# A decoder layer on eight cores: which projections stage one makes, and which follow in stage two

## The chip, the cores and the metric

One Trainium2 chip, eight cores, one program on all of them. A core takes 256 of the 2048 positions (and 16 rows of halo from its neighbour), reads all weights from HBM itself, and exchanges nothing. The time of a run is that of the slowest core, in microseconds; the time of a kernel is the median of its runs.

## The reference

All in float32; D = 1024, halves of 512. The pooling windows reach back over positions, so a core needs its halo for xa only.

```
mod = silu(c) @ w_ada + b_ada; shift, scale, gate = split(mod, 3)
h = layer_norm(x) * (1 + scale) + shift
xa, ga, u, v, gb = split(h @ w_in)             # five times 512 columns
ya = (windowed means of xa, 2/4/8/16, less xa) @ w_pool, per group * pool_scale * silu(ga)
yb = gelu(u) * (w_s @ layer_norm(gelu(v)) + b_s) * silu(gb)    # 128-position chunks, 4 heads
y = concat(ya, yb) @ w_out
out = layer_norm(2 ** 0.25 * x + gate * y) * ln_g + ln_b
```

## The kernel before, in words

The queue of each engine is written out by hand: what one engine issues first it does first, and semaphores order the engines. There is no planner.

**Precision.** TensorE multiplies in fp32r. Each operand is split: ScalarE copies the float32 to a rounded high part (L390 `high_a`, L400 `high_b`), VectorE subtracts to get the low part (L532 `low_a`, L537 `low_b`), and a product is three matmuls (L762 to L764). So a weight block goes DMA, ScalarE, VectorE, TensorE.

**Stage one** runs over the eight channel tiles k of h. For each, SyncE loads a 1 MB block of w_ada (L262) and 768 KB of w_a (L267), the columns of xa, v and u. VectorE sums the shift and scale columns (L558, a multiply with accumulation over w_ada), ScalarE and VectorE make h of the tile, high and low (L410, L416, L582), and TensorE adds the tile's products to eight PSUM banks: xa in banks 0 to 3 (272 columns, halo included), v in 4 and 5 (512 columns), u in 6 and 7 (256 columns each). w_a has 4 landing slots and 3 slots for its split parts.

**Stage two** runs over 16 units of w_b, 512 KB each: 4 of gb, 4 of ga, 4 of w_out for yb, 4 of w_out for ya, with 6 landing slots and 4 split slots; the last two units use the memory of h. TensorE does 24 matmuls of 256 columns for a gate unit; between them come the sum of w_sgu (L868) and the SGU product (L857). An output unit has five pieces of the output (`OUT_PIECES`): three of 512 columns, two of 256. The pooling product (L881) stands behind the first output unit. Units 12 to 15 and the held-back part of unit 11 (`LATE`) are done piece by piece, so that the pieces of the output become final one after the other.

**Around it.** GpSimd makes the pooled sums (L335 to L340), after all four groups of xa are copied (L467, L468). ScalarE: gelu of v and u, a table load for Silu (L477), normalisation of v (L484), silu of gb (L489) and ga (L498), y_high (L424). VectorE: statistics of v, `sgu_bias` (L608), gb times u (L601), `y_sgu` (L622, L629), `y_pool` (L637), `y_low` (L643), and eight column sums of w_ada for the output gate (`gate_of`, again L558), set between the splits. The tail (L652 to L676) multiplies each output piece with the gate, adds x, and normalises.

The vectors (c, b_ada, pool_scale, sgu_ln) come as one load of 44 columns on 128 partitions; ScalarE's first work on them is c_tanh (L431).

## Time and profile before

| | |
|---|---|
| median of two runs | 131.19 us (131.15 and 131.23) |
| the profiled execution | 130.52 us |
| its span, first to last instruction, slowest core | 128.8 us |
| spans of the eight cores | 126.6 to 128.8 us |
| mean granted clock of TensorE, cores 0 to 7 | 0.964, 0.967, 0.892, 0.893, 0.985, 0.976, 0.891, 0.894 |
| busy in the span | PE 104.5, DVE 102.9, ACT 61.2, POOL 30.7 us |
| HBM read | 30.27 MB, 243 GB/s over the span |

PE is TensorE, PEld its weight loads, DVE VectorE, ACT ScalarE, POOL GpSimd, SP SyncE. The profile is one execution, seen on the slowest core, core 2. Matmuls overlap in the rows, so what a matmul costs is read from the distance of their starts. A granted clock of 1.00 is 2.4 GHz.

In the section below, a timeline row is: start, duration, engine, line, operation, tiles and shapes, count, and in brackets the engine's idle time ahead of it with what ended it. A row of the windows gives, for each engine, busy us and the number of instructions, then the granted clock, the busy share of the DMA engines and their GB/s. A row of the groups gives busy us and the mean ns of one, then idle time and its releaser.

### The profile page before, as it was taken

Reading aid. Unit: us, or ns where it says so; the run is one execution under the profiler, and the core shown is the slowest. Engines: PE = TensorE matmul, PEld = TensorE weight load, DVE = VectorE, ACT = ScalarE, POOL = GpSimd, SP = SyncE. Lnnn points to the kernel's source line nnn. Section 1 sums busy time; section 2 is a strip of 40 time slices with the busy share of each in tenths; the row PEclk is TensorE's granted clock in tenths of the full one; section 3 lists DMA queues with packets and bytes.
Section 4 is the critical chain, followed back from the end, with each engine's and each line's share of the span. In section 5 each row is a group of like instructions: output and inputs, shape, how many; then the busy total and the mean of one; then the engine's idle time right before and its main releaser. Section 6 shows DMA issues by size and latency. Waiting matters only on the chain.

```text
span 128.8 us, 1739 instructions; the slowest of 8 cores (126.6 to 128.8 us)
## 1 busy us (share of the span) xinstructions
PE 104.5 (81%) x618; PEld 93.4 (73%) x618; DVE 102.9 (80%) x194; ACT 61.2 (48%) x102; POOL 30.7 (24%) x43
## 2 busy tenths in 40 slices
PE   0064699999695989949999999999899999999400
PEld 0044359999695978939997999999688877889400
DVE  0078799989778998978767569999999996697991
ACT  4029794570816617089966958002926803004010
POOL 2005100000000000000789999900000000018850
PEclk9999999999999999999888888888888888888875
DMA  3799999999999999959899999999969200000224
GB/s 60 215 321 327 307 337 310 311 323 350 340 322 321 340 324 301 330 189 280 101 338 332 341 341 327 358 333 298 350 252 369 83 0 0 8 0 0 81 81 163
DMA packets 7384, 31.43 MB, mean 244 GB/s; under 512 B 1216, under 2 KB 1472, under 8 KB 5840
## 3 DMA queue, kind: packets, MB, share of 16 engines
q1 hardware_dynamic: 7232, 31.30, 75.8%
q10 hardware_dynamic: 144, 0.02, 0.3%
q8 instruction: 5, 0.08, 0.3%
q14 instruction: 3, 0.02, 0.1%
HBM read 30.27 MB, written 1.05 MB: 243 GB/s over the span
## 4 chain that ended last, share of the span: by engine, by line
DMA 29%; DVE 27%; PE 26%; ACT 7%; SPq 4%; issue 3%; POOL 1%; DVEq 1%; ACTq 0%
DMA w_float<-in_w_a 29%; PE banks L762 8%; PE banks L764 7%; PE banks L763 7%; DVE w_ada L558 5%; DVE w_low L537 5%; DVE x_norm L653 2%; ACT w_high L390 2%; DVE y_low L643 2%; DVE h_low L537 2%; SPq L262 2%; PE banks L881 2%; ACT w_high L400 1%; DVE w_low L532 1%; DVE v_stats L587 1%
## 5 line engine op out<-in xcount | busy, mean ns | idle before, releaser
L762 PE MATMUL banks<-h_high,w_high 128*128 128x256 f32 (+1 forms) x128 | 39.4, 308 | 4.9 <-DVE h_low L582 4.9
L763 PE MATMUL banks<-h_low,w_high 128*128 128x256 f32 (+1 forms) x128 | 38.3, 299 | 0.0
L764 PE MATMUL banks<-h_high,w_low 128*128 128x256 f32 (+1 forms) x128 | 38.2, 299 | 0.0
L558 DVE SCALAR_TENSOR_TENSOR w_ada<-w_ada,c_row 128x1024 f32<-128x1024 f32 x24 | 28.8, 1224 | 4.0 <-DMA w_ada<-in_mods 2.9
L762 PEld LDWEIGHTS banks<-h_high,w_high 128*128 128x128 f32 x128 | 26.8, 209 | 6.5 <-DVE w_low L532 5.4
L763 PEld LDWEIGHTS banks<-h_low,w_high 128*128 128x128 f32 x128 | 26.7, 209 | 0.6 <-issue 0.3
L764 PEld LDWEIGHTS banks<-h_high,w_low 128*128 128x128 f32 x128 | 26.8, 209 | 0.0
L390 ACT ACTIVATE w_high<-w_float 128x512 fp32r<-128x512 f32 (+2 forms) x22 | 14.0, 661 | 15.3 <-DMA w_float<-in_w_a 15.3
L537 DVE TENSOR_TENSOR w_low<-w_float,w_high 128x1024 fp32r<-128x1024 f32 x14 | 18.8, 1352 | 1.8 <-ACT w_high L400 1.8
L532 DVE TENSOR_TENSOR w_low<-w_float,w_high 128x512 fp32r<-128x512 f32 (+2 forms) x22 | 15.9, 738 | 3.5 <-ACT w_high L390 3.3
L400 ACT ACTIVATE w_high<-w_float 128x1024 fp32r<-128x1024 f32 x14 | 14.5, 1059 | 3.2 <-DMA w_float<-in_w_b 2.3
L762 PE MATMUL banks<-w_high,y_high 128*128 128x512 f32 (+1 forms) x30 | 11.8, 392 | 0.5 <-DVE y_low L643 0.5
L347 POOL TENSOR_SCALAR xa_over_window<-xa_over_window,halo_keep 128x64 f32<-128x64 f32 x1 | 0.5, 455 | 48.0 <-ACT xa_over_window L468 48.0
L763 PE MATMUL banks<-w_low,y_high 128*128 128x512 f32 (+1 forms) x30 | 11.5, 382 | 0.0
L764 PE MATMUL banks<-w_high,y_low 128*128 128x512 f32 (+1 forms) x30 | 11.4, 382 | 0.0
L364 POOL TENSOR_TENSOR z_rstd<-z_var_eps,minus_half 128x1 f32<-128x1 f32 x2 | 1.9, 956 | 33.2 <-DVE z_var_eps L661 33.2
L424 ACT ACTIVATE y_high<-x_norm_turned 128x512 fp32r<-128x512 f32 x4 | 2.5, 632 | 12.0 <-DVE x_norm_turned L629 8.9
L513 ACT ACTIVATE x_norm<-x_norm,z_rstd 128x512 f32<-128x512 f32 (+1 forms) x2 | 1.2, 616 | 14.6 <-POOL z_rstd L364 14.6
L782 PE MATMUL banks<-identity,c_silu 128*128 128x128 f32 x8 | 1.9, 424 | 7.7 <-DVE c_silu L682 7.7
L762 PEld LDWEIGHTS banks<-w_high,y_high 128*128 128x128 f32 x30 | 6.6, 219 | 1.6 <-issue 0.7
L764 PEld LDWEIGHTS banks<-w_high,y_low 128*128 128x128 f32 x30 | 6.6, 220 | 0.8
L763 PEld LDWEIGHTS banks<-w_low,y_high 128*128 128x128 f32 x30 | 6.6, 219 | 0.8
(100 smaller groups left out, 181.5 us busy)
## 6 DMA issues: line engine op xcount, KB each, us to landing
w_ada<-in_mods SPq DMA_DIRECT2D x12, 1024.0 KB, 14.0
w_float<-in_w_b SPq DMA_DIRECT2D x16, 512.0 KB, 11.6
w_float<-in_w_a SPq DMA_DIRECT2D x8, 768.0 KB, 16.0
x<-in_x SPq DMA_DIRECT2D x2, 512.0 KB, 6.4
w_ada<-in_rows SPq DMA_DIRECT2D x2, 512.0 KB, 6.8
out<-x_norm SPq DMA_DIRECT2D x3, 256.0 KB, 2.0
w_sgu_turned<-in_w_sgu SPq DMA_DIRECT2D x1, 256.0 KB, 12.7
w_pool_sb<-in_w_pool SPq DMA_DIRECT2D x1, 256.0 KB, 12.8
```

Of the source, the lines that this page charges most:

```text
L262: sp.dma_start(mF[:, i % M_SLOTS, :, :], mods[i]).then_inc(m_landed[i % M_SLOTS], 16)
L390: nc.scalar.activation(a_split(k)[0][:, cut], a_land(k)[:, cut], ACT.Copy).then_inc(w_high, 1)
L400: nc.scalar.activation(b_split(n)[0], b_land(n), ACT.Copy).then_inc(w_high, 1)
L532: vec.tensor_tensor(low, a_land(k)[:, part_cols(k, part)], high.bitcast(F32), ALU.subtract).then_inc(w_low, 1)
L537: vec.tensor_tensor(low, b_land(n), high.bitcast(F32), ALU.subtract).then_inc(w_low, 1)
L558: vec.scalar_tensor_tensor(out=block_of, in0=block_of, scalar=1.0, in1=c_row[:, :], op0=ALU.mult, op1=ALU.mult, accum_out=total).then_inc( ...
L643: vec.tensor_tensor(pair_of(yL, pair), pair_of(y, pair), pair_of(yH, pair).bitcast(F32), ALU.subtract)\
L653: dve_steps.then(dve, vec.scalar_tensor_tensor(out=z[:, j, cut], in0=xt[:, j, cut], scalar=ALPHA, in1=tmp, op0=ALU.mult, op1=ALU.add))
L762: mm(to, sh, mh, start=start, stop=False, **check)
L763: mm(to, sh, ml, start=False, stop=False, **check)
L764: return mm(to, sl, mh, start=False, stop=stop, **check)
L881: last = mm(bank[:, POOLED_BANK + g // 2, g % 2 * TOKENS:(g % 2 + 1) * TOKENS], wp[:, g * P:(g + 1) * P], pooled[:, g, :], start=True, sto ...
```

## The change

Stage one's w_a holds v, u, gb and ga (2048 columns, 1 MB a tile) in the place of xa, v and u. They fill the eight banks: v 0 and 1, u 2 and 3, gb 4 and 5, ga 6 and 7. Stage two's w_b begins with four units of 512 KB for xa, one per pooling group, with all eight channel tiles of h in one unit, in the order 3, 2, 1, 0; then the eight units of w_out. So stage two has 12 units, not 16.

With it: w_a has 3 landing slots (4 before), w_b 6 slots for landing and 6 for the split parts (4 before), and no unit uses h's memory. Tile 7's load of w_a comes in two halves, and so does tile 0's. The w_sgu load moves ahead in SyncE's queue, w_pool back. GpSimd masks and pools each group as soon as it is copied; before it waited for all four, and did v's reciprocal roots after the first. The Silu table is loaded, and silu of gb and ga done, at the end of stage one. The pooling product stands behind the third output unit, not the first; output units 8 and 9 are done whole, and only 10 and 11 piece by piece. The vectors are loaded as 44 rows of 128, turned by a transpose on TensorE and copied by ScalarE before c_tanh.

```diff
-A_COLS = 3 * HALF
+A_COLS = 4 * HALF
-A_CUTS_FEW, A_CUTS_MANY = (0, 2 * HALF, A_COLS), (0, HALF // 2, HALF, 2 * HALF, A_COLS)
+A_CUTS_FEW, A_CUTS_MANY = (0, 2 * HALF, A_COLS), (0, HALF, 2 * HALF, 3 * HALF, A_COLS)
-A_LAND, A_SLOTS = 4, 3
-B_LAND, B_SLOTS = 6, 4
+A_LAND, A_SLOTS = 3, 3
+B_SLOTS = 6
+XA_GROUPS = (3, 2, 1, 0)
+OUT_FIRST = len(XA_GROUPS)
 OUT_LAST = OUT_FIRST + KT // 2
+B_UNITS = OUT_FIRST + KT
+PIECEWISE = B_UNITS - 2
-GATES_AFTER = (6, 8, 10, 11)
+GATES_AFTER = (5, 7, 8, 9)
...
...            (ScalarE, from the end of stage one)
             high_b(0)
             high_b(1)
-            for g, w in enumerate(WINDOWS):
-                act.wait_ge(xa_done, g + 1)
-                ... (xa and xa / window, four groups)
             for j in range(TILES):
                 ... (gelu of v)
+            ... (gelu of u, Silu table, silu of gb)
             high_b(2)
             act.wait_ge(a_done, KT)
+            ... (silu of ga)
+            high_b(3)
             for j in range(TILES):
                 ... (v normalised)
+                if j == 0:
+                    copy_xa(0)
+            copy_xa(1)
+            high_b(4)
             high_b(5)
+            copy_xa(2)
             y_high_of(2)
             y_high_of(3)
+            copy_xa(3)
+            for n in range(6, PIECEWISE):
+                high_b(n)
+                if n == OUT_LAST:
+                    y_high_of(0)
+                    y_high_of(1)
+            high_b(PIECEWISE)
+            high_b(PIECEWISE + 1)
...
...            (VectorE, its queue from the end of stage one)
+ low_b 0, 1, v_stats 0, 1, v_offset 0, 1, low_b 2, gb_gate 0, 1, low_b 3, sgu_bias, low_b 4, 5, y_sgu, y_low 2, 3,
+ gate(0,0), low_b 6, gate(0,1), low_b 7, gate(1,0), gate(1,1), low_b 8, y_pool 0, 1, y_low 0, 1, low_b 9,
+ gate(2,0), gate(2,1), low_b 10, gate(3,0), gate(3,1), gate columns, low_b 11
...
...            (TensorE, stage two)
+            def xa_unit(nth):
+                g = XA_GROUPS[nth]
+                high, low = b_split(nth)
+                wait_split_b(pe, nth)
+                for k in range(KT):
+                    cut = slice(k * P, (k + 1) * P)
+                    last = product(bank[:, XA_BANK[g], 0:COLS], high[:, cut], low[:, cut], hH[:, k, :], hL[:, k, :],
+                                   start=(k == 0), stop=(k == KT - 1))
+                last.then_inc(xa_done, 1)
+            pe.wait_ge(v_gelu, TILES)
+            xa_unit(0)
+            xa_unit(1)
+            pe.wait_ge(ws_masked, 1)
+            pe.wait_ge(ones_ready, 1)
+            pe.wait_ge(gb_silu, 1)
+            mm(bank[:, WS_BANK, :], ones[:, :], ws[:, :], start=True, stop=True).then_inc(ws_summed, 1)
+            pe.wait_ge(ga_silu, PAIRS)
+            sgu_product()
+            pe.wait_ge(u_gelu, PAIRS)
+            xa_unit(2)
+            xa_unit(3)
             pe.wait_ge(bias_ready, 1)
+            pe.wait_ge(xa_copied, G)
             pe.wait_ge(y_low, 2)
...
             pe.wait_ge(y_low, 4)
+            for n in range(OUT_LAST, PIECEWISE):
+                ... (all pieces; at OUT_LAST also the late pieces of unit 7)
             for piece, (j, *_) in enumerate(OUT_PIECES):
-                for n in range(OUT_LAST, B_UNITS):
+                for n in range(PIECEWISE, B_UNITS):
                     if piece == 0:
-                        if n == B_UNITS - 2:
+                        if n == B_UNITS - 1:
                             gate_as_rows()
```

## Rows read from the trace of the kernel before

**Rows 1.** The cores' view: span and mean granted clock.

```profile
core 2: 128.8 us, clock 0.892
...
core 5: 126.6 us, clock 0.976
```

**Rows 2.** Windows of core 2: stage one, stage two, late in stage two.

```profile
30.00:35.00 5.00, 4.03 (x28) 3.59 (x28) 4.14 (x8) 2.59 (x4) 0.00 (x0) 1.00 0.99 333
70.00:75.00 5.00, 5.00 (x40) 5.00 (x39) 2.68 (x7) 4.46 (x10) 4.45 (x8) 0.81 0.98 324
100.00:105.00 5.00, 5.00 (x24) 4.29 (x24) 5.00 (x8) 2.96 (x3) 0.00 (x0) 0.81 0.08 34
```

**Rows 3.** The page: busy tenths and granted clock in 40 slices.

```profile
PE   0064699999695989949999999999899999999400
...
PEclk9999999999999999999888888888888888888875
```

**Rows 4.** ScalarE's timeline: first high parts of tiles 1 and 6.

```profile
20.73 1.06 ACT L390 ACTIVATE w_high<-w_float 128x1024 fp32r<-128x1024 f32 x1 [0.79 <-DMA w_float<-in_w_a]
...
49.01 0.42 ACT L390 ACTIVATE w_high<-w_float 128x256 fp32r<-128x256 f32 x1 [3.35 <-DMA w_float<-in_w_a]
```

**Rows 5.** VectorE's timeline: the last w_ada block of stage one.

```profile
52.45 1.23 DVE L558 SCALAR_TENSOR_TENSOR w_ada<-w_ada,c_row 128x1024 f32<-128x1024 f32 x1 [0.30 <-DMA w_ada<-in_mods]
```

**Rows 6.** TensorE's timeline: tiles 6 and 7, and stage two.

```profile
53.36 0.39 PE L764 MATMUL banks<-w_high,h_low 128*128 128x512 f32 x1
53.59 0.28 PE L762 MATMUL banks<-h_high,w_high 128*128 128x256 f32 x1
...
54.88 0.28 PE L764 MATMUL banks<-h_high,w_low 128*128 128x256 f32 x1
57.07 0.36 PE L762 MATMUL banks<-h_high,w_high 128*128 128x272 f32 x1 [1.91 <-DVE h_low L582]
...
74.02 0.30 PE L764 MATMUL banks<-h_high,w_low 128*128 128x256 f32 x1
...
76.02 0.30 PE L764 MATMUL banks<-h_high,w_low 128*128 128x256 f32 x1
```

**Rows 7.** TensorE's timeline: the SGU product and the pooling product.

```profile
82.15 2.30 PE L857 MATMUL banks<-w_sgu_turned,v_gelu 128*128 128x128 f32 x16
...
94.65 2.27 PE L881 MATMUL banks<-pooled_less_x,w_pool_sb 128*128 128x256 f32 x8
```

**Rows 8.** Groups by line: column sums and splits on VectorE.

```profile
L558 DVE SCALAR_TENSOR_TENSOR w_ada<-w_ada,c_row 128x1024 f32<-128x1024 f32 x24 | 28.8, 1224 | 4.0 <-DMA w_ada<-in_mods 2.9 <-POOL x_offset L325 1.1
...
L537 DVE TENSOR_TENSOR w_low<-w_float,w_high 128x1024 fp32r<-128x1024 f32 x14 | 18.8, 1352 | 1.8 <-ACT w_high L400 1.8
```

**Rows 9.** ScalarE's timeline: c_tanh, and the normalisations of v.

```profile
6.91 0.21 ACT L431 ACTIVATE c_tanh<-vector_cols 128x8 f32<-128x8 f32 x1 [4.20 <-DMA vector_cols<-in_vectors]
...
70.32 3.19 ACT L484 ACTIVATE v_gelu<-v_gelu,v_offset,v_rstd 128x128 f32<-128x128 f32 x8
```

**Rows 10.** GpSimd's timeline: first and last instruction of pooling group 3.

```profile
75.53 1.50 POOL L335 TENSOR_TENSOR sum_a<-xa_over_window 128x270 f32<-128x270 f32 x1
...
82.03 1.59 POOL L340 TENSOR_TENSOR pooled_less_x<-sum_b,xa 128x256 f32<-128x256 f32 x1
```

**Rows 11.** VectorE's timeline: y_sgu and y_low of the yb half.

```profile
86.90 1.65 DVE L622 SCALAR_TENSOR_TENSOR gate_b<-banks,vector_cols,b_sgu_rows 128x256 f32<-128x256 f32 x4
88.47 1.28 DVE L629 TENSOR_TENSOR x_norm_turned<-gate_b,u_gelu 128x512 f32<-128x512 f32 x2
89.84 1.29 DVE L643 TENSOR_TENSOR y_low<-x_norm_turned,y_high 128x512 fp32r<-128x512 f32 x2
```

**Rows 12.** VectorE in the tail: a group by line, then timeline rows.

```profile
L652 DVE TENSOR_TENSOR gate_b<-banks,c_row 128x512 f32<-128x512 f32 x3 | 2.1, 692 | 2.9 <-PE banks L764 2.9
...
109.70 0.69 DVE L652 TENSOR_TENSOR gate_b<-banks,c_row 128x512 f32<-128x512 f32 x1 [1.27 <-PE banks L764]
...
117.41 1.73 DVE L653 SCALAR_TENSOR_TENSOR x_norm<-x,gate_b 128x512 f32<-128x512 f32 x1
```

More of the change, by code:

```diff
@@ L471, in _ @@
                 nc.scalar.activation(gv[:, j, :], bank[:, V_BANK + j, :], ACT.Gelu).then_inc(v_gelu, 1)
+            act.wait_ge(u_done, 1)
+            for pair in range(PAIRS):
+                nc.scalar.activation(ug[:, pair, :], bank[:, U_BANK + pair, :], ACT.Gelu).then_inc(u_gelu, 1)
+            nc.scalar.activation(silu_first[:, :], minus_half[:, 0:1], ACT.Silu)
+            act.wait_ge(gb_done, 1)
+            for pair in range(PAIRS):
+                nc.scalar.activation(sgb[:, pair, :], bank[:, GB_BANK + pair, :], ACT.Silu).then_inc(gb_silu, 1)
             high_b(2)
@@ L722, in _ @@
             gate_of(1, 0)
+            gate_of(1, 1)
             low_b(8)
-            y_sgu()
-            y_low_of(2)
-            y_low_of(3)
-            gate_of(1, 1)
+            for pair in range(PAIRS):
+                y_pool(pair)
+            y_low_of(0)
+            y_low_of(1)
             low_b(9)
             gate_of(2, 0)
+            gate_of(2, 1)
             low_b(10)
-            for pair in range(PAIRS):
-                y_pool(pair)
-            low_b(11)
-            y_low_of(0)
-            y_low_of(1)
-            gate_of(2, 1)
-            low_b(12)
             gate_of(3, 0)
-            low_b(13)
             gate_of(3, 1)
@@ L809, in _ @@
                 high, low = a_split(k)
+                parts = A_PARTS[k]
                 wait_split_a(pe, k, 0)
                 pe.wait_ge(h_low, k + 1)
-                for g in range(G):
-                    if g == 2 and A_PARTS[k] > 2:
-                        wait_split_a(pe, k, 1)
-                    if k == 0:
-                        pe.wait_ge(x_copied, g + 1)
-                    cut = slice(g * P, (g + 1) * P)
-                    last = product(bank[:, g, 0:COLS], high[:, cut], low[:, cut], hH[:, k, :], hL[:, k, :],
-                                   start=(k == 0), stop=(k == KT - 1))
-                    if k == KT - 1:
-                        last.then_inc(xa_done, 1)
@@ L822, in _ @@
-                wait_split_a(pe, k, A_PARTS[k] - 2)
+                if k == 0:
+                    pe.wait_ge(x_copied, TILES)
+                for j in range(TILES):
+                    last = token_product(j, k, bank[:, V_BANK + j, :], high[:, 0:HALF], low[:, 0:HALF])
+                    if k == KT - 1:
+                        last.then_inc(v_done, 1)
+                wait_split_a(pe, k, parts // 4)
+                if k == 0:
+                    pe.wait_ge(x_copied, 2 * TILES)
+                last = channel_product(k, U_BANK, high[:, HALF:2 * HALF], low[:, HALF:2 * HALF])
@@ L823, in _ @@
+                if k == KT - 1:
+                    last.then_inc(u_done, 1)
+                wait_split_a(pe, k, parts // 2)
                 if k == 0:
                     pe.wait_ge(x_copied_dve, len(COPIED_DVE))
-                    pe.wait_ge(x_copied, len(COPIED_ACT))
-                for j in range(TILES):
-                    last = token_product(j, k, bank[:, V_BANK + j, :], high[:, HALF:2 * HALF], low[:, HALF:2 * HALF])
-                    if k == KT - 1:
-                        last.then_inc(v_done, 1)
@@ L896, in _ @@
                         continue
[L897 to L898 removed]
                     last = out_product(n, piece, start=(n == OUT_FIRST), stop=False)
[L900 to L901 removed]
+                if n not in LATE:
+                    last.then_inc(b_done, 1)
+                if n == OUT_LAST - 2:
                     pool_product()
```

223 lines of the change are left out of this document (98 added, 125 removed).

## The prediction

> **What bounds the kernel now.** I read the cores first [rows 1]: 128.8 us on the slowest, core 2, with a mean granted clock of 0.892; core 5 had 0.976 and 126.6 us. The windows of core 2 [rows 2] show three regimes. In stage one (30 to 35 us) the DMA is full at 333 GB/s and TensorE idles 1 us in 5 at clock 1.00. In stage two (70 to 75) TensorE is full and its clock is 0.81. At 100 to 105 the loads are over (34 GB/s) and TensorE and VectorE are both at 5.00 of 5.00. The page's slices (3.22 us each) [rows 3] show that the clock falls at slice 20, 61 us, and stays down until the products end.
>
> Stage one is paced by its loads. ScalarE waits for the DMA before tile 1 at 20.73 and before tile 6 at 49.01 [rows 4]: (49.01 - 20.73)/5 = 5.66 us a tile, for 1.049 MB of w_ada and 0.786 MB of w_a, 324 GB/s. VectorE gets the last w_ada block from the DMA at 52.45 [rows 5], and TensorE starts tile 7 at 57.07 after idling for it [rows 6], 4.6 us later.
>
> TensorE's prices are differences of starts [rows 6]. At clock 1.00: 0.23 us for 512 columns, (54.88 - 53.59)/11 = 0.117 for 256. At 0.81: (76.02 - 74.02)/15 = 0.133 for 256; for 512 I take 0.23 x 0.133/0.117 = 0.262, and for 272 columns I scale by width: 0.125 and 0.142. From 61.4 to the end of the products stage two is nearly all TensorE; from 109.70 the tail is VectorE's [rows 12].
>
> **Stage one, part by part.** All work is moved, so total bytes and matmuls stay. A tile of w_a grows to 1.049 MB, so a tile needs 2.097 MB / 0.324 = 6.47 us. TensorE's share of a tile was 12 x 0.125 + 6 x 0.23 + 12 x 0.117 = 4.3 us; now it is 6 x 0.23 + 36 x 0.117 = 5.6: it still fits under the load. VectorE gains half of a 1024-wide subtraction (mean 1.35, over both stages [rows 8]), 0.6 to 0.7 us, on the 5.2 I add up for its tile; it fits. Seven tiles of 0.262 MB more stand ahead of the last w_ada block: it lands at 52.45 + 7 x 0.262/0.324 = 58.1. The chain to TensorE is as before but with a first piece of 512 columns, not 256: + 0.5, so tile 7 starts at 58.1 + 4.6 + 0.5 = 63.2 and ends 5.6 later, at 68.9. Before it ended at 61.4 (57.07 + 4.3). **Stage one: + 7.5 us.**
>
> Three small edits of it. The landing slots fall from four to three, so SyncE issues w_a of tile k + 3 only when tile k is split, with the later w_ada blocks behind it in its queue; at that point w_ada and w_a of k + 2 and w_ada of k + 3 are queued, over 9 us of transfer, so I take nothing. The vectors arrive as 44 rows and are turned by one transpose and one copy, some 0.9 us more on the chain to c_tanh (which waited 4.2 us for that load, landing at 6.9 [rows 9]); a load of fewer, longer runs may land up to 2 us sooner. Either way (-1 to + 1) tile 1 still waits for its DMA, so it costs nothing. The two halves of tile 7's load cover the order of the pieces only.
>
> **Stage two on core 2's clock.** It loses 192 matmuls of 256 (25.6 us) and gains 96 of 272 (13.6), so - 12.0. Against 7.5 that would be 4.5 us won; I follow the queues to see what is late instead. TensorE: groups 3 and 2 of xa take 3.4 each, to 75.7; the sum of w_sgu, 1.3, to 77.0. The SGU product needs v normalised. ScalarE's queue after the last split of tile 7 (63.8): two high parts (2.0), gelu of v (1.1) and u (1.1), the Silu table and its first use (1.5), silu of gb (1.05), one high part, silu of ga, one high part (3.0), then eight normalisations, 3.2 [rows 9], with one xa copy (0.55) among them: 77.0. So no stall at 0.81, and 0.7 us at 1.00. SGU product 2.2 [rows 7], to 79.2; groups 1 and 0 of xa to 86.0.
>
> The chain y_sgu to y_low needs 1.65 + 1.28 + 0.6 + 1.29 us [rows 11], and VectorE reaches it some 2 us after the SGU product because two splits stand ahead of it: about 85.5 to 87, beside the last xa groups. The copy of the last xa group is the new wait: 0.75, so the output products start at 86.8. Three units of 9 x 0.262 + 6 x 0.133 = 3.16 us (96.3), the pooling product 2.0 (98.3 [rows 7]), one early half unit 1.6 (99.9). y_pool, y_high and y_low of the last pair take 2.4 after 98.3: TensorE waits till 100.7. Then unit 8 with the late pieces 4.75, unit 9 3.16, the first piece of unit 10 0.79, the gate rows 1.1, of unit 11 0.79: **the first output piece is done at 111.3.** Before, VectorE took it at 109.70 [rows 12].
>
> VectorE from 87: eight gate sums (1.22 each), six splits (1.35 each at most, [rows 8]), y_pool and y_low 3.0, and the wait for the pooling product, about 1 to 2: 109 to 110. So it isn't later than TensorE here, but it is within 2 us of it. GpSimd starts the pooling at 75.5, with group 3, which took 8.1 us here (75.53 to 83.6 [rows 10]); all four are at most 15, so 90.5, ahead of their use at 96.3. Nothing. SyncE's last w_ada block waits for the first pair of gate sums, about 89, and the last two w_b units and the rows of ln stand behind it; 3.1 MB at 0.324 ends at 99 to 101, and their users come at 99 or later. Nothing.
>
> **The tail.** Before it took 19.1 us from the first piece, in which VectorE waited 2.9 - 1.27 = 1.6 us for TensorE between the pieces [rows 12]. Now only two units are done piece by piece (1.6 us a piece of 512), and VectorE needs 2.1 for one: the waits go. One instruction of it took 1.73 us where its likes took 0.69 [rows 12]; its range is 19.1 - 1.6 = 17.5 down to 16.5, and I take 16.9. The gate rows' copy holds the start by 0.4. Span: 111.3 + 0.4 + 16.9 = 128.6 against 128.8. The profiled execution was 130.52, 1.7 above its span, and the median of two 131.19. So 131.19 - 0.2 = **131.0 us**. In one line: + 7.5 in stage one, - 12.0 in its successor, so the output products start 4.6 earlier (86.8 for 91.4, just after [rows 11] end); before, units 8 to 10 whole, half of 11 and the first piece of the last four units stood ahead of the first z piece, 14.2 us, now units 4 to 9 and two pieces, 20.5: + 6.3; waits of 0.8 in the place of 1.0; the tail 1.8 shorter, its start included. That is - 0.2.
>
> **Rivals.** First, **the clock stays at 1.00** on cores 2, 3, 6 and 7, as it did on core 5, or the 0.81 falls on less work. With 1.00 all prices in stage two are those of [rows 6], the first piece is done at 108.3 and VectorE (107.0 for its own queue, 108.8 with the gate rows) decides: 108.8 + 16.9 = 125.7, so 128.1 us. For it: core 5 ran at 0.976 with the same code. Against: core 2 has been at 0.81 throughout [rows 2]. It decides as soon as the four cores keep 1.00 for most of stage two. Chance 0.20, with all cases of a schedule tighter than I draw it.
>
> Second, slower: **0.81 comes already in stage one**. Before, TensorE had gaps there (the digits 6, 5 and 4 in its line of [rows 3]). Tile 0 starts at 19.2, at half the pace for its first 3 us, and now ends at about 27; TensorE then needs 5.6 us for tiles that come every 6.47, so it is busy without a gap till about 50. At 0.81 a tile costs 36 x 0.133 + 6 x 0.262 = 6.4 us: the backlog of tile 0 is then never worked off, stage one ends at 27 + 7 x 6.4 = 71.8, 2.9 later than 68.9, and all after it on TensorE with it: 131.5, 133.9 us. It decides if the fall comes before about 45 us. Against it: no fall comes in slices 5 to 9, though TensorE's line reads 9 there [rows 3]. Chance 0.15.
>
> The Trainium skill (TensorE: Matmul & The Clock Gate, the note on the peak-current limiter under "Seeing it yourself") says that a whole die falls to 13/16 of its clock once three of its cores run dense matmuls. By that rule the second rival is likely, and the first all but excluded. The trace agrees with the ratio (0.81 [rows 2]) but not with the reach: core 2 ran stage one at 1.00 while all its neighbours ran the same program, and core 5 kept a mean of 0.976 to the end [rows 1].
>
> Third, **three landing slots starve the DMA**: each w_a load waits for a split that was free before. Five tiles at 1 us would give 136. The queued 9 us speak against it; it needs a split more than 9 us late. Chance 0.05. That the change doesn't do what it says isn't a case: the products are written out, and their order is fixed per queue.
>
> **How the numbers follow.** The forecast has 0.60, with 129.3 to 132.7 of its own (a tail of 16.5 to 17.5, a y chain 1 us late, 0.5 us of uncertain start in stage one either way). The range reaches over the first two rivals: 127.7 (the first, with the short tail) to 134.4 (the second, with 0.5 of stalls). Two per cent, about what a measurement here can tell from no change, is 128.6 to 133.8. Faster 0.21, within 0.57, slower 0.22.
>
> **What would show it.** Stage one's ScalarE waits 6.5 us apart; tile 7's products starting at 63 and ending at 69; the output products starting near 87 on the 0.81 cores; the first z piece at 111 to 112; VectorE without waits for TensorE after it. It would be wrong if the granted clock changes place, if the DMA rate in stage one isn't 324 GB/s, or if VectorE, which then has some 2 us of slack before the tail, is late.

## The result, and the profile after

The changed kernel took 134.09 us (median of 11 executions, 133.2 to 135.84), the kernel before beside it 131.59 us (10 executions). The ratio is 1.018, with a 95% interval of 1.012 to 1.024: slower, by about 1.8%, where 131.0 us and no change were forecast. The time lies within the forecast range. A ratio, here and below, leaves out executions that are over 1.5% above their kernel's fastest or have one die slowed at a lower clock, while a median is over all of them.

First the cores of the changed kernel, in its profiled execution. That one took 135.76 us, 1.7 above the median.

```profile
core 4: 129.7 us, clock 0.957
core 5: 133.6 us, clock 0.948
```

Two things differ from [rows 1]. No core fell to 0.81: the lowest mean of the eight is 0.935. And one core stands 2.4 us or more behind all others, which span 129.7 to 131.2 us. The page of core 5 shows its granted clock in 40 slices of 3.34 us, and the chain of work that ended last:

```profile
PE   0436999999999979799999404997993979993000
...
PEclk9999999999999999999999975699999999999955
...
GB/s 68 273 302 330 300 326 299 336 358 326 378 319 324 321 334 351 250 319 273 58 140 195 322 338 347 352 330 246 31 76 417 421 28 0 5 2 0 78 78 157
```

Against [rows 3] the 8 from 61 us on is gone; there is a dip of a few slices instead, right behind slices in which TensorE is 4 tenths busy or idle. In the same execution the DMA carries 58, 140 and 195 GB/s in the three slices from 63 to 73 us, in the middle of a stretch that should be full. Loads have 40% of the chain that ended last, those of w_b 14%.

Core 4 is the core nearest to what was forecast for a clock of 1.00. ScalarE's timeline shows the pace of stage one:

```profile
22.38 1.06 ACT L397 ACTIVATE w_high<-w_float 128x1024 fp32r<-128x1024 f32 x1 [3.17 <-DMA w_float<-in_w_a]
...
54.20 1.06 ACT L397 ACTIVATE w_high<-w_float 128x1024 fp32r<-128x1024 f32 x1 [3.46 <-DMA w_float<-in_w_a]
```

These are tiles 1 and 6: (54.20 - 22.38)/5 = 6.36 us a tile; 6.47 was forecast. TensorE's timeline of the same core (start, duration, and in brackets the idle time ahead and what ended it):

```profile
63.08 0.47 PE L766 MATMUL banks<-w_high,h_high 128*128 128x512 f32 x1 [0.26 <-DVE h_low L590]
...
68.83 0.29 PE L766 MATMUL banks<-h_high,w_high 128*128 128x272 f32 x1
...
76.67 2.02 PE L868 MATMUL banks<-w_sgu_turned,v_gelu 128*128 128x128 f32 x16 [0.76 <-ACT v_gelu L497]
...
85.93 0.47 PE L766 MATMUL banks<-w_high,y_high 128*128 128x512 f32 x1 [1.18 <-DVE y_low L651]
...
97.72 3.56 PE L891 MATMUL banks<-pooled_less_x,w_pool_sb 128*128 128x256 f32 x8 [3.22 <-POOL pooled_less_x L348]
...
103.70 0.50 PE L766 MATMUL banks<-w_high,y_high 128*128 128x512 f32 x1 [0.95 <-DVE y_low L651]
```

Tile 7 starts at 63.08 (63.2 forecast), the xa groups at 68.83 (68.9), the SGU product waits 0.76 us (0.7), the output products start at 85.93 (86.0 by the prices at 1.00). Up to here the starts of the forecast for a clock of 1.00 hold to 0.1 us, though the wait ahead of the output products is for y_low, 1.18 us, where one for the last xa copy, 0.75 us, was forecast. Then the pooling product [rows 7] waits 3.22 us for GpSimd and takes 3.56 us itself. The windows of this core show why it takes that long:

```profile
88.00:94.00 6.00, 6.00 (x36) 5.21 (x35) 6.00 (x9) 0.30 (x1) 5.68 (x5) 1.00 0.64 206
94.00:100.00 6.00, 2.78 (x11) 2.14 (x10) 1.89 (x2) 0.00 (x0) 3.24 (x5) 0.83 0.90 329
...
100.00:105.00 5.00, 4.05 (x15) 2.95 (x15) 3.83 (x7) 3.34 (x5) 0.00 (x0) 0.87 0.06 25
```

The clock (the third number from the end) is 1.00, then 0.83 and 0.87: part of these windows at the lower level, 1.2 GHz, right after TensorE has stood idle. 6 x 0.17 + 5 x 0.13 = 1.7 us of full clock are lost. Where no wait stands ahead of it, as in the first try at VectorE's queue below, the same product takes 1.89 to 1.97 us. The first output piece and the end, on VectorE [rows 12]:

```profile
113.35 0.69 DVE L660 TENSOR_TENSOR gate_b<-banks,c_row 128x512 f32<-128x512 f32 x1 [1.17 <-PE banks L768]
```

113.35 where 108.3 to 108.8 was forecast at 1.00; then 16.35 us to the end at 129.7 (16.9 forecast). So what is missing, 4.6 to 5.1 us, lies between 86 and 113 us, and 3.2 + 1.7 = 4.9 us account for it.

What GpSimd does meanwhile, core 4, against [rows 10]; the first line is the mask of group 3, the last the end of group 0:

```profile
75.20 0.34 POOL L364 TENSOR_SCALAR xa_over_window<-xa_over_window,halo_keep 128x16 f32<-128x16 f32 x1 [3.69 <-ACT xa_over_window L489]
...
81.42 0.33 POOL L364 TENSOR_SCALAR xa_over_window<-xa_over_window,halo_keep 128x16 f32<-128x16 f32 x1
...
86.36 2.24 POOL L364 TENSOR_SCALAR xa_over_window<-xa_over_window,halo_keep 128x16 f32<-128x16 f32 x1
88.69 1.42 POOL L343 TENSOR_TENSOR sum_a<-xa_over_window 128x258 f32<-128x258 f32 x1
...
94.60 1.18 POOL L364 TENSOR_SCALAR xa_over_window<-xa_over_window,halo_keep 128x16 f32<-128x16 f32 x1
...
96.85 0.72 POOL L348 TENSOR_TENSOR pooled_less_x<-sum_a,xa 128x256 f32<-128x256 f32 x1
```

It starts at 75.20 (75.5 forecast), never idles, and ends at 97.6: 22.4 us, where at most 15 were forecast.

Core 5 has the second wait. ScalarE's timeline:

```profile
72.22 1.06 ACT L407 ACTIVATE w_high<-w_float 128x1024 fp32r<-128x1024 f32 x1 [3.17 <-DMA w_float<-in_w_b]
73.18 1.07 ACT L483 ACTIVATE gate_a<-banks 128x512 f32<-128x512 f32 x2
77.13 1.06 ACT L407 ACTIVATE w_high<-w_float 128x1024 fp32r<-128x1024 f32 x1 [2.88 <-DMA w_float<-in_w_b]
78.09 1.63 ACT L497 ACTIVATE v_gelu<-v_gelu,v_offset,v_rstd 128x128 f32<-128x128 f32 x4
```

It stands in its queue at the high parts of units 2 and 3, whose loads are late, with the normalisations of v behind them. TensorE's SGU product waits for those:

```profile
81.95 3.75 PE L868 MATMUL banks<-w_sgu_turned,v_gelu 128*128 128x128 f32 x16 [7.04 <-ACT v_gelu L497]
```

This wait is 7.0 us on core 5, 4.5, 4.0, 3.4 and 2.8 on cores 0, 7, 3 and 2, and 0.8 to 1.5 on the others. The pooling wait is 3.2 us where this one is short, and 2.2 or less where it is long (none on core 0): the later SGU product hides part of it. The first output piece comes at 113.4 to 114.9 us on seven cores and at 117.3 on core 5, so 7 us is the worst of eight in this one execution, and not what the median holds.

### The profile page after: what moved, and what is told of

It is laid out like the page before. It is cut to its first block, busy times and chain, and to the rows that moved or that the text cites. A ratio compares the mean times of both kernels' runs of the same rounds, so it can differ in the third digit from the quotient of the medians.

```text
span 133.6 us, 1725 instructions; the slowest of 8 cores (129.7 to 133.6 us)
## 1 busy us (share of the span) xinstructions
PE 99.7 (75%) x619; PEld 88.4 (66%) x619; DVE 100.8 (75%) x188; ACT 60.5 (45%) x97; POOL 34.0 (25%) x46
## 4 chain that ended last, share of the span: by engine, by line
DMA 40%; DVE 18%; POOL 16%; PE 12%; ACT 7%; issue 3%; SPq 1%; DVEq 1%; POOLq 0%; ACTq 0%
DMA w_float<-in_w_a 22%; DMA w_float<-in_w_b 14%; POOL pooled_less_x L348 4%; POOL sum_a L343 4%; DMA x<-in_x 4%; POOL xa_over_window L364 3%; DVE w_low L540 3%; POOL sum_b L343 3%; DVE x_stats L558 3%; ACT w_high L397 2%; PE banks L809 2%; DVE x_norm L661 2%; PE banks L766 2%; DVE z_stats L664 2%; PE banks L768 2%
## 5 line engine op out<-in xcount | busy, mean ns | idle before, releaser
L766 PE MATMUL banks<-h_high,w_high 128*128 128x256 f32 (+1 forms) x128 | 36.6, 286 | 0.0
L397 ACT ACTIVATE w_high<-w_float 128x1024 fp32r<-128x1024 f32 (+1 forms) x20 | 17.3, 879 | 19.6 <-DMA w_float<-in_w_a 19.6
L540 DVE TENSOR_TENSOR w_low<-w_float,w_high 128x1024 fp32r<-128x1024 f32 (+1 forms) x20 | 20.0, 1009 | 7.3 <-ACT w_high L397 7.2
L768 PEld LDWEIGHTS banks<-h_high,w_low 128*128 128x128 f32 x128 | 24.3, 189 | 0.0
L545 DVE TENSOR_TENSOR w_low<-w_float,w_high 128x1024 fp32r<-128x1024 f32 x12 | 15.0, 1260 | 8.9 <-ACT w_high L407 8.9
L766 PE MATMUL banks<-w_high,y_high 128*128 128x512 f32 (+1 forms) x40 | 14.4, 360 | 1.9 <-DVE y_low L651 1.1
L767 PE MATMUL banks<-w_low,y_high 128*128 128x512 f32 (+1 forms) x40 | 13.9, 348 | 0.0
L768 PE MATMUL banks<-w_high,y_low 128*128 128x512 f32 (+1 forms) x40 | 13.9, 348 | 0.0
L766 PE MATMUL banks<-w_high,h_high 128*128 128x512 f32 x16 | 7.5, 467 | 2.3 <-DVE h_low L590 2.3
L868 PE MATMUL banks<-w_sgu_turned,v_gelu 128*128 128x128 f32 x16 | 3.8, 429 | 7.0 <-ACT v_gelu L497 7.0
L868 PEld LDWEIGHTS banks<-w_sgu_turned,v_gelu 128*128 128x128 f32 x16 | 3.5, 330 | 7.8 <-issue 7.8
L809 PE MATMUL banks<-identity,x_norm 128*128 128x128 f32 x16 | 5.8, 451 | 2.1 <-ACT x_norm L452 2.1
```

Of the source, the lines that this page charges most:

```text
L397: nc.scalar.activation(a_split(k)[0][:, cut], a_land(k)[:, cut], ACT.Copy).then_inc(w_high, 1)
L540: vec.tensor_tensor(low, a_land(k)[:, part_cols(k, part)], high.bitcast(F32), ALU.subtract).then_inc(w_low, 1)
L545: vec.tensor_tensor(low, b_land(n), high.bitcast(F32), ALU.subtract).then_inc(w_low, 1)
L766: mm(to, sh, mh, start=start, stop=False, **check)
L767: mm(to, sh, ml, start=False, stop=False, **check)
L768: return mm(to, sl, mh, start=False, stop=stop, **check)
```

## The experiments

Theory A: the pooling chain on GpSimd is late, and TensorE's wait with the lower clock behind it is the loss. Theory B: ScalarE's queue at w_b loads is the loss. Rivals: C, the small broadcast loads slow the DMA in a stretch where they now fall; D, the clock takes back whatever is gained; E, the path from the end of stage one to the first y_low is too long for the four xa groups that now cover it, so a wait comes back under another name. The ratios below are each against the kernel before, run on the same chip beside it; that kernel took 128.2 to 129.3 us there. The experiments ran on four chips: the two kernels again, VectorE's queue, first try, and pooling repaired too on one, called the second here; pooling made short to no broadcast loads on a third; the kernel before with late pooling, the change with its pooling repaired, VectorE's queue, second try, and order and pooling on a fourth; the last two on a fifth. Which chip the first comparison ran on isn't known. Outside it the changed kernel was run unaltered on the second alone, so where a ratio of another chip is set beside its 1.032, that is a comparison across chips.

**The two kernels again.** Both unaltered, on the second chip.

> The kernel before, unaltered. It answers whether the granted clock of 0.81 belongs to the program or to the chip it ran on: if to the program, four cores or more show about 0.81 from 61 us on; if to the chip, all cores show 0.95 or more in the mean. Time 1.00 of itself.

> The changed kernel, unaltered, beside the kernel before on this chip. Every theory expects 1.018 of the kernel before, give or take 0.006; the profile shows both waits: TensorE's pooling product waiting some 3 us for GpSimd, and the SGU product waiting 1 to 7 us for ScalarE, different from core to core. It is the base for the edits beside it.

The kernel before took 128.74 us there (128.98 in the 17 executions beside the changed one), and its profiled execution has means of 0.963 to 0.981 on all cores and none at 0.81. The changed kernel: 132.32 us, ratio 1.032 (1.026 to 1.038), above the 1.012 to 1.024 that was expected. So the 0.81 of [rows 2] doesn't come with every execution of the program, and on this chip the change costs 3.2% and not 1.8%. That the kernel before is spared the 0.81 here fits; but the changed kernel, which had it in neither of its profiles, is 1.8 us faster here as well, so the chips differ in more than that. The first output piece starts at 106.6 to 109.0 us on the cores of the kernel before and at 110.8 to 113.2 on those of the changed one. Both waits are there: 1.5 to 3.2 us at the pooling product and 0.4 to 4.4 us at the SGU product.

The kernel before took 128.31 us beside the next four runs. Their expected times count from 134 us, the changed kernel's time in the first comparison, so that a time which meets one proves little: the ratios and the waits decide.

**Pooling made short.** The window additions and the count factors are left out, so that GpSimd has a mask and a subtraction for each group.

```
-                for level in range(g + 1):
+                for level in range(0):
...
-                pool_steps.then(pool, gp.tensor_tensor(first, first, count_fix[:, g, :], ALU.mult))
```

> The changed kernel, with GpSimd's window sums and the count factor left out (the pooled value is xa over its window less xa), so GpSimd has 8 of its 22 pooling instructions (four masks, four subtractions). Theory A (the pooling chain, 22 us from the first xa copy to the last subtraction, holds the pooling product and all behind it): the product waits for GpSimd no more (2 to 3.2 us of TensorE), nor does the granted clock fall to 0.5 behind it; 3 to 5 us faster than the changed kernel, 129.5 to 131. Theory B (the SGU product waits because v is normalised behind two splits that wait for their loads): that wait, 1.6 to 7 us, stays, and the time falls by 1 us or less. Theory D (the clock takes it back): with the waits gone cores go to 0.81 as before the change, and 1 us or less is won.

129.82 us, ratio 1.009 (1.003 to 1.014). The pooling wait is gone on all cores, and what each core takes now follows its SGU wait: 121.9 to 123.9 us with waits of 0.4 to 1.2 us, 126.4 to 127.1 with 3.2 to 3.5, and 129.1 with 6.1 us. The time is that of the slowest of eight, so one core with a late w_b load takes the gain of the other seven. A and B both cost time.

**Normalisations first.** On ScalarE the high parts of units 2 and 3 go behind the normalisations of v.

```
-            high_b(2)
             act.wait_ge(a_done, KT)
...
-            high_b(3)
             for j in range(TILES):
...
+            high_b(2)
+            high_b(3)
             copy_xa(1)
```

> The changed kernel, with ScalarE's high parts of w_b units 2 and 3 moved behind the normalisations of v. Theory B: the SGU product's wait for the normalised v falls from 1.6 to 7 us to under 1.5 on all cores, and the slowest core wins 2 to 4 us: 130 to 132. Theory A: pooling still starts with the first xa copy and takes 20 us, so the wait moves to the pooling product, and 1 us or less is won.

131.29 us, ratio 1.025 (1.017 to 1.032). The SGU wait is gone on every core, but B's gain of 2 to 4 us didn't come: TensorE waits 4.8 to 5.2 us for y_low at the start of the output products instead, again with the lower clock behind it. Rival E's wait is there. And the pooling wait is gone too, with GpSimd's chain as long as ever (71.6 to 96.9 us on core 7): it starts 2 us sooner and TensorE comes to its product later. So A's wait is seen only where TensorE is early enough.

**Both.**

> Both edits together: no window sums, v normalised ahead of the splits of units 2 and 3. A and B together: 127 to 129.5, with TensorE's waits in stage two under 3 us in all. Theory D (clock): the waits go, but TensorE is then without gaps and cores 2, 3, 6 and 7 are granted 0.81 in stage two again; 130 to 131.

128.90 us, ratio 1.006 (1.001 to 1.012), cores 123.5 to 126.4 us, a y_low wait of 2.8 to 3.6 us left. The waits of A and B are gone on every core, and the time is in the 127 to 129.5 that A and B together expected; D's 130 to 131 isn't seen.

**No broadcast loads.** The halo factor, the count factors and the bias rows of the SGU are set to 1 by GpSimd rather than loaded; these three inputs are ignored.

```
-            sp.dma_start(bsB[:, :], rows[:, 0:HALF].broadcast_to([P, HALF])).then_inc(rows_landed, 16)
...
+            gp.memset(bsB[:, :], 1.0).then_inc(rows_landed, 16)
```

> The changed kernel without the three broadcast loads (halo_keep, window_over_count, b_sgu_rows are set to 1 on GpSimd instead). Theory C (these loads are the slow stretch of 58 to 195 GB/s at 60 to 70 us that makes w_b units 2 and 3 late on some cores): the stretch is gone, ScalarE waits for w_b under 1 us, and the slowest core falls to its neighbours: 131 to 132. Against C: the stretch stays, with another load in it, and the time is 134 as now.

131.64 us, ratio 1.025 (1.016 to 1.034). Windows from 62 to 66 us of core 3 in the changed kernel (second chip), and then the same of this one; the last two numbers are the DMA engines' busy share and GB/s:

```profile
62.00:66.00 4.00, 4.00 (x33) 3.92 (x33) 3.94 (x12) 3.98 (x7) 0.00 (x0) 1.00 0.49 150
```

```profile
62.00:66.00 4.00, 4.00 (x34) 3.96 (x34) 3.41 (x8) 3.27 (x7) 0.00 (x0) 1.00 1.02 309
```

All eight cores have 286 to 315 GB/s in that window now, against 83 to 236 in the changed kernel, and the SGU wait is 0.6 to 2.4 us instead of 0.4 to 4.4. In the run with pooling made short, on this chip and with the loads in place, the window has 62 to 255 GB/s and the wait is 0.4 to 6.1 us. On no core does ScalarE still wait for units 2 and 3. So the late w_b loads of B come from these three loads, 0.3 MB in pieces of 4 to 2048 bytes. The Trainium skill (DMA: Bandwidth & Descriptors, "Why small descriptors are slow") gives each packet a fixed cost. The four cores at 207 to 236 GB/s with a busy share of 0.98 to 1.03 agree with that; the four at 83 to 154 GB/s have shares of 0.27 to 0.51, so there the engines were idle, and no run here shows what held them. The time barely moves, as the pooling wait of 3.2 us stays, on all eight cores.

**VectorE's queue, first try.** Normalisations first, and y_sgu ahead of the low parts of units 4 and 5.

```
             sgu_bias()
-            low_b(4)
-            low_b(5)
             y_sgu()
+            low_b(4)
             y_low_of(2)
             y_low_of(3)
+            low_b(5)
```

> High halves of output units 2 and 3 behind the v normalisations on ScalarE, and the SGU's y_sgu ahead of the low halves of units 4 and 5 on VectorE. Theory A with B (two late chains, each a wait that ends in TensorE's idleness): the SGU wait is gone, the y_low wait ahead of the output products is at most 2 us instead of 4.8 to 5.2, the pooling wait of some 3 us is left; time 1.00 to 1.01 of the kernel before. Rival E (the chain from the end of stage one to the first y_low is itself longer than the four xa units that cover it, about 25 us against 12.5 us and the SGU product): the wait only changes its name, output products start no earlier than 86.5 us, time 1.018 to 1.03. Rival C (DMA): no change against the order of c1_after, 1.018.

130.76 us, ratio 1.010 (1.006 to 1.014), cores 126.1 to 127.7. The wait for y_low fell only to 3.7 to 4.1 us. It was moved, not removed, and the output products start at 86.3 us on core 7: E looked right. The pooling wait of some 3 us that was expected to be left isn't there on any core. GpSimd's chain ends 0.1 to 1.3 us before its product is reached, on core 7 at 95.98:

```profile
96.12 1.97 PE L891 MATMUL banks<-pooled_less_x,w_pool_sb 128*128 128x256 f32 x8
```

**Pooling repaired too.** The halo masks are taken over by ScalarE's copy, and the pooling product is cut in two, groups 3 and 2 one unit earlier.

```
+                nc.scalar.activation(XS[:, g, 0:HALO], bank[:, XA_BANK[g], 0:HALO], ACT.Identity, bias=0.0, scale=keep_w[:, g:g + 1])
...
+                if n == OUT_LAST - 3:
+                    pool_product(1)
                 if n == OUT_LAST - 2:
-                    pool_product()
+                    pool_product(0)
```

> As e5_y_first, and GpSimd's halo masks folded into ScalarE's copy of each xa group (its scale is keep over window), so that GpSimd has only the window additions and the count factors, and the pooling product cut in two: groups 3 and 2 after output unit 5, groups 1 and 0 after unit 6, with y_high and y_low of each half behind it. Theory A: the pooling wait of 3 us and the 1.7 us of half clock behind it are gone, 3 to 5 us less than e5_y_first, 0.97 to 0.99 of the kernel before. Rival D (the clock takes it back: once TensorE doesn't wait, it is granted 0.81 in stage two as in the kernel before): waits gone but output units of 3.8 us instead of 3.1, 1.00. Rival C (DMA sets it): 1.00 to 1.02, TensorE idle at waits for w_b loads instead.

131.39 us, ratio 1.024 (1.018 to 1.029): a miss of all theories' numbers, with C's 1.02 the nearest and for none of C's reasons. This run couldn't show what the repair is worth, as the run before it, with pooling unrepaired, had no pooling wait either. On core 7 the output products start at 87.8 us, 1.5 later. 0.6 of that is a later stage one; the added copy of 16 columns takes ScalarE only 0.14 us a group, and VectorE's two y_low took 2.23 us for 1.70. What slowed VectorE isn't settled. The y_low wait grows to 4.8 us, and the windows of core 7 show what that costs:

```profile
80.00:88.00 8.00, 3.22 (x25) 0.94 0.88 312
88.00:94.00 6.00, 6.00 (x18) 0.51 0.06 25
```

From 88 to 94 us the mean clock is 0.51, so TensorE runs at 1.2 GHz for all but a moment of these six: 2.9 us lost there, and 0.5 in the window ahead. With a wait of 3.7 us (the run before this one) the same core has 0.87 and 0.89 in these two windows, 1.7 us lost. Cores 2 and 3 are, besides, at 0.81 from 102 us to the end of the products: D's rival, on two cores of eight.

**The kernel before with late pooling.** One added line.

```
+            pool.wait_ge(b_done, 7)
             for g in range(1, G):
                 pool_group(g)
```

> The kernel before, with one wait added: GpSimd starts the window additions of groups 1 to 3 only when seven units of stage two are done (about 84 us instead of 70.7). Nothing else changes. Those three groups took 13 us there, so they would end near 97 us, against a pooling product that was due at 93.6. Theory A (a late pooling chain alone costs what the change cost): TensorE waits 3 to 4 us at the pooling product, then runs some 3.4 us at half clock, together 4 to 5.5 us, 1.03 to 1.045. Rival C (DMA or the stage-one order is the cause, pooling only where the wait happens to show): the wait is made good later, 1.00 to 1.015. Rival F (GpSimd's own pace was the trouble: its chain runs faster away from VectorE's two-input work): the chain takes under 10 us, no wait, 1.00.

136.37 us, ratio 1.054 (1.047 to 1.061), more than the forecast 1.03 to 1.045. GpSimd's three groups run from 84.0 to 97.9 us on core 7, and TensorE waits twice:

```profile
89.46 1.03 PE L882 MATMUL banks<-pooled_less_x,w_pool_sb 128*128 128x256 f32 x4
93.94 1.01 PE L882 MATMUL banks<-pooled_less_x,w_pool_sb 128*128 128x256 f32 x2 [3.45 <-POOL pooled_less_x L340]
97.96 1.22 PE L882 MATMUL banks<-pooled_less_x,w_pool_sb 128*128 128x256 f32 x2 [3.02 <-POOL pooled_less_x L340]
```

6.5 us of waits, not 3 to 4: the product was reached at 89.5 us, not 93.6, because the y_low wait ahead of it is gone on this core. The chain took 13.9 us, not under 10, so F has no support. Late pooling by itself, with all else as before, costs more than the whole change did. It is also later: the chain ends 8.4 us after TensorE has reached the product, against 3.2 us in the changed kernel.

**The change with its pooling repaired and nothing else.**

> The changed kernel with the pooling repaired and nothing else: halo masks folded into ScalarE's copies, pooling product in two halves, after output units 5 and 6. All reference outputs are computed. Theory A with B (two waits of about equal worth): pooling wait and its half clock gone, SGU wait left: 2.5 to 3.5 us less than the changed kernel, 1.005 to 1.015 of before. Rival D (clock takes it back): 1.02. If the SGU wait alone mattered: no change against 1.03.

132.71 us, ratio 1.008 (1.003 to 1.013). That ratio rests on 4 of the 14 executions. The 5 in which every core has a mean clock of 0.92 or more have a median of 131.12 us, and the 6 such of the kernel before 128.89: 1.017. Executions of 131.78 and 132.84 us, with no core below 0.94, are only in the second count; a late w_b load would make such ones, and they have no trace. The cores split by the SGU wait: 127.6, 127.7 and 129.0 us where it is 3.8 to 4.0 us, 124.0 to 125.3 where it is 0.6 to 1.9. No core waits at the pooling product. That is the result of the shortened pooling again, now with nothing left out.

**VectorE's queue, second try.** In the first try VectorE idled from 70.3 to 74.1 us behind a low part whose high part wasn't made. Now it does u times its gate and the SGU bias there; on TensorE the sum over w_sgu comes ahead of the second xa group for it.

```
-            low_b(2)
             for pair in range(PAIRS):
                 gb_gate(pair)
-            low_b(3)
             sgu_bias()
+            low_b(2)
+            low_b(3)
```

> As e5_y_first, and VectorE uses its 3.8 us of idleness at 70.3 us for the product of u with its gate and for the SGU bias (its sum over w_sgu moved ahead of the second xa unit on TensorE) before it takes up the splits of units 2 and 3. Theory G (the y_low wait of 3.7 to 4.8 us in e5_y_first is VectorE's in-order queue, not the length of the data path): y_low lands at 83 us instead of 86, wait under 1 us and no half clock before the output products; these then start at 83 to 83.5 us. The pooling chain then is late by more, 5 to 6 us, so the time gains little: 1.00 to 1.01. Rival E (the path is too long in itself): output products start at 86 us or later, 1.01. Rival D (0.81 granted): 1.01 to 1.02.

131.46 us, ratio 1.014 (1.009 to 1.019). The y_low wait falls to 1.7 to 2.3 us and the output products start at 84.2 us on core 7 instead of 86.3, where E had 86 or later: the wait was VectorE's order, as G says, and not the length of the path. The pooling wait comes back, 1.8 to 3.4 us, with the lower clock on core 7: what was won ahead of the pooling product is lost at it.

```profile
84.17 0.47 PE L766 MATMUL banks<-w_high,y_high 128*128 128x512 f32 x1 [2.31 <-DVE y_low L651]
96.14 3.57 PE L891 MATMUL banks<-pooled_less_x,w_pool_sb 128*128 128x256 f32 x8 [3.40 <-POOL pooled_less_x L348]
```

**Order and pooling.**

> As e7_vector_order with the pooling of e10_pool_only. Theory A with G: no wait over 1.2 us between stage one and the tail on any core, no stretch at half clock, span 121 to 122.5 us on each core, 0.965 to 0.975 of the kernel before. Rival D (the clock takes it back: granted 0.81 in stage two of some cores once nothing idles TensorE): up to 25 us of products at 0.81 cost 4 to 5 us on those cores, 1.00. Rival C (DMA): waits for w_b loads appear in the output units, 1.00.

130.49 us, ratio 0.998 (0.993 to 1.003); in the profiled execution the cores take 124.1 to 125.9 us. The 0.965 to 0.975 that A with G expected isn't reached. The clock is 1.00 on core 7 from 70 us to the end of the products, so there D isn't what was left (cores 0, 4 and 6 have means of 0.71 to 0.91 from 95 to 100 us). Another wait was, of 2.6 to 2.7 us on every core:

```profile
98.23 0.50 PE L769 MATMUL banks<-w_high,y_high 128*128 128x512 f32 x1 [2.72 <-DVE y_low L654]
```

**Gate sums left out.** VectorE's eight column sums for the gate aren't made (the gate is its bias alone); all loads stay.

> The changed kernel with VectorE's eight column sums for the gate left out (the gate columns are the bias alone; the loads stay), which is 10 to 14 us less two-input work on VectorE, four of the sums beside GpSimd's last two groups. Theory H (GpSimd's small operations are held up by VectorE's, so the pooling chain was stretched from what its own operations take): the chain, 22.4 us from 73.8 to 96.2 us on core 7 of the changed kernel, shrinks to 18 to 19 us, the masks of 2.24 and 1.18 us to about 0.33 us, and the pooling wait to under 1 us. Rival I (GpSimd has its own pace, the chain is as long as its 24 operations are): the chain stays at 22 us and the wait at 3 us. Time by H 1.00 to 1.015, by I 1.03.

Core 3, GpSimd's timeline:

```profile
84.37 1.41 POOL L364 TENSOR_SCALAR xa_over_window<-xa_over_window,halo_keep 128x16 f32<-128x16 f32 x1
85.86 1.42 POOL L343 TENSOR_TENSOR sum_a<-xa_over_window 128x258 f32<-128x258 f32 x1
...
90.06 0.33 POOL L364 TENSOR_SCALAR xa_over_window<-xa_over_window,halo_keep 128x16 f32<-128x16 f32 x1
...
91.46 0.74 POOL L348 TENSOR_TENSOR pooled_less_x<-sum_a,xa 128x256 f32<-128x256 f32 x1
```

The chain takes 73.2 to 92.2 us, 19.0 instead of 22.4, the fourth mask 0.33 us instead of 1.18, the third 1.41 instead of 2.24, and no core waits at the pooling product. So 3.4 of the 22.4 us are the doing of VectorE's column sums. The Trainium skill (SBUF — State Buffer, "Who interferes with whom") says that a VectorE instruction with two inputs in SBUF contends with a GpSimd instruction that reads SBUF; the trace agrees: a mask of 16 columns takes 0.34 us at 75.20 us on core 4 of the changed kernel, where VectorE is idle, and 2.24 us at 86.36 us, beside a column sum and a low part. The time, 130.97 us and 1.019 (1.013 to 1.026), is set by three cores with SGU waits of 2.6 to 3.9 us (125.9 to 128.0); the other five end at 122.7 to 123.9.

**Order again.** VectorE's products with the pooled halves ahead of two gate sums.

```
             low_b(7)
-            gate_of(1, 0)
             y_pool(1)
-            gate_of(1, 1)
+            gate_of(1, 0)
             y_low_of(1)
             low_b(8)
             y_pool(0)
             y_low_of(0)
+            gate_of(1, 1)
             low_b(9)
```

> As e8_order_and_pool, with VectorE's products of the pooled halves and their low halves ahead of two of the gate's column sums. In e8_order_and_pool TensorE still waited 2.7 us for y_low at 95.2 us with VectorE busy at other things. Theory G (queue order on VectorE): that wait falls to under 1 us, 1 to 2.5 us less, 0.98 to 0.99 of before. Rival J (VectorE is the bound from 84 to 106 us, where it was idle for under 2 us in e8_order_and_pool): what is saved ahead comes back at the last column sums and the gate's rows before the first z piece, 0.995 to 1.00.

128.68 us, ratio 0.999 (0.994 to 1.004), cores 123.0 to 125.4 us. The late y_low wait fell from 2.7 to 1.1 us. On core 7 VectorE is 10.4 of 11 us busy from 84 to 95 and 10.0 from 95 to 106, and the gate's rows now wait for it, 0.24 us:

```profile
104.01 1.09 PE L789 MATMUL banks<-identity,gate_cols 128*128 128x128 f32 x8 [0.24 <-DVE gate_cols L750]
```

The first output piece starts at 106.3 us on the best core and 109.1 on the worst; the kernel before had 106.6 to 109.0. J's number came, and G's didn't: the changed order, with its waits covered, is the kernel before again, no more. That VectorE is the bound there, as J says, is not shown. TensorE is as busy in the two stretches, 10.75 and 9.9 of 11 us, and no run takes work from VectorE in this order.

## Why the prediction was wrong

- **Stage one** was right: 6.36 us a tile for 6.47, tile 7 at 63.08 for 63.2, end at 68.83 for 68.9. The landing slots, the halves and the turned vectors cost nothing that shows.
- **The work of TensorE in stage two** was right: the output products start at 85.93 for 86.0 at a clock of 1.00.
- **The step that failed** is "all four are at most 15, so 90.5, ahead of their use at 96.3. Nothing". The chain measured 22.4 us and ended at 97.6. The start (75.20) was right, the size wasn't, and the trace of the kernel before already held a larger one. On its core 2 group 0 and its mask begin at 61.61, the other three groups at 68.10, and these end with [rows 10] at 83.62:

```profile
61.61 0.46 POOL L347 TENSOR_SCALAR xa_over_window<-xa_over_window,halo_keep 128x64 f32<-128x64 f32 x1 [48.03 <-ACT xa_over_window L468]
...
68.10 0.61 POOL L335 TENSOR_TENSOR sum_a<-xa_over_window 128x258 f32<-128x258 f32 x1
```

  Three groups alone are 15.5 us, and group 0 is 2.3 more: 17.8 (on core 7 of the second chip 16.4 and 2.3, so 18.7). The change has four masks for the one, 4.1 us together on core 4 against 0.46, and that is the growth from 18.7 to 22.4 us. Of the 22.4, 3.4 come from VectorE's column sums beside the chain (the run without the gate sums; part of that lies in the masks). A wait of 3.2 us was charged at nothing.
- **What a wait costs** was missing as a term. Behind the pooling wait TensorE ran at 1.2 GHz for a while: 1.7 us more. Together 4.9 us: 113.35 for the first output piece instead of 108.3 to 108.8.
- **"So no stall at 0.81, and 0.7 us at 1.00"** was right for a core whose w_b loads are in time (0.76 on core 4) and wrong for the kernel, whose time is that of its slowest core: 7.0 us on core 5. The forecast queued ScalarE's high parts by their durations alone and never asked whether their loads had landed. It looked at the last w_b loads only.
- **The clock.** The likeliest case took 0.81 on four cores to the end, worth 3 us from stage two (111.3 against 108.3). It came on none in the profile of the changed kernel. This error (-3) and the two waits (+5 and more) partly cancel, and it is luck that the time still lies in the range; the mechanism of neither was in the forecast's case. The first rival had the clock right and would have given 128.1 us.
- **The tail** was right within 0.6 us: 16.35 for 16.9.
- **The other rivals.** Starved slots did not show in any run. 0.81 in stage one is in no trace. But [rows 1] has a mean of 0.892 for a fall at 61 us, so the means of 0.81 to 0.85 that executions of other kernels have on pairs of cores need a fall well ahead of that, in stage one. With order and pooling repaired (below 0.84 on a pair in 7 of 13) they took 130.5 to 131.3 us where the others took 128.0 to 129.8. The changed kernel has no mean below 0.90.

Shown: late pooling alone costs 5.4% in the old kernel; with pooling repaired the changed one has 1.008, or 1.017 by the wider count, where it has 1.032 unrepaired on another chip; the SGU wait orders the cores that are left, and goes with the three small loads or with the order of ScalarE's queue; with both and VectorE's queue mended the ratio is 0.998 and 0.999. Left open: what holds the DMA engines idle at 63 to 70 us on some cores and not on others, and which engine bounds the mended order.

## What to carry to other kernels

When a change moves a side engine's chain later, add up that chain instruction by instruction in its new place, with what the other engines do there, before charging it at nothing; take the size from a measured chain, not from a bound. A load wait in the middle of an in-order queue counts for everything behind it, on the slowest core and not on the core you read. And where TensorE must wait some 3 us, charge the clock behind it as well, up to 1.7 us here. Last, a wait that is mended can uncover or cover another: the pooling wait went by itself when the products ahead of it came late, and came back when they didn't.

## What the runs showed of the hardware

What a wait of TensorE costs in clock isn't a function of its length. In the kernel with order and pooling repaired, waits of 1.6 and 2.7 us on core 7 were followed by 1.00; a wait of 3.2 us (core 4 of the changed kernel) and one of 3.7 us (core 7, first try) lost 1.7 us each, one of 4.8 us (core 7, pooling repaired too) lost 3.4. But on core 6 of the changed kernel on the second chip a wait of 3.2 us was followed by 1.00, and in the kernel before one of 1.97 us on core 7 by a mean of 0.72 from 88 to 94 us.

The level of 0.81 came on pairs of neighbouring cores. Among 186 executions on the four chips of the experiments 41 had cores with a mean below 0.87: cores 0 and 1, or 2 and 3, or 4 and 5, or two of these pairs. The count takes only those that were at 0.81 for most of their time, as a core at 1.00 and 0.81 alone has a mean of 0.87 with (1 - 0.87)/0.19, two thirds, of it at 0.81; [rows 1] itself, with its 0.892, would not be in it. The chips differ: 34 of 63 executions on one, 1 of 33 and 1 of 47 on two others. On the first of these the kernel before had it in 14 of 23; the changed kernel had it in none of its 18 executions, but in one of them (133.96 us, on the second chip) cores 2, 3, 6 and 7 have 0.90, the same four as in the first profile. The Trainium skill (TensorE: Matmul & The Clock Gate, "Seeing it yourself") puts it on whole dies; that holds for the 4 executions with cores 0 to 3, and for none of the 36 with a single pair, nor for the first profile, which has a pair on either die.
